# Root and reciprocal as per-token columns, between two layers and in a layer norm

## What was changed

Sums over channels become columns (one number per token, the token on the partition): the squares are the stationary side of the product, and a column of ones moves. Root and reciprocal then work on one column per tile; a diagonal of the reciprocals is multiplied by ones on TensorE to spread them over the partitions again. Between the layers the norm of a tile runs two tiles behind its combination (three before), its steps stand between the halves of the combination, and TensorE multiplies constants by the identity between the modulation products ahead of the combination. In the layer norm GpSimd's additions of squares go, the modulation products are placed anew, and the first row sum comes after four scaled groups.

```diff
@@ -456,6 +456,8 @@
 
             return (1, 4, 3, 6, 5, 7)[(out_step(mt, product) - 1) % 6]
 
+        LN_SCALED = 2 * KD + 1
+
         def row_done(l, k):
 
             return 28 * l + out_step(k % 4, 3 if k < 4 else 4)
@@ -501,6 +503,8 @@
         wdiag = scratch[:, 0:2 * NT * P].rearrange("p (c t n) -> p c t n", c=2, t=NT)
         xout = slot_span(0, NT * D).rearrange("p (t n) -> p t n", t=NT)
         gate_row = slot(14).rearrange("p (c n) -> p c n", c=2)
+        rdiag = scratch[:, 2 * HEADS * QK:2 * HEADS * QK + T].rearrange("p (t n) -> p t n", t=NT)
+        ndiag = [scratch[:, 2 * NT * P + b * P:2 * NT * P + (b + 1) * P] for b in range(2)]
         sq_sum = scratch[:, 0:T]
         sq_one = [scratch[:, T:2 * T], scratch[:, 2 * T:3 * T]]
 
@@ -787,6 +791,8 @@
                                          5: row_sum[:, 0, i, :], 6: row_sum[:, 1, i, :], 7: row_sum[:, 2, i, :]}[product]
                                 last = pe.matmul(PS[:, out_bank(mt, product), 0:SEG], left, right, start=(i == 0), stop=(i == 3))
                             last.then_inc(ev("wo_mm"), 1)
+                        if l == 1 and q == 0 and product == 1:
+                            mod_columns(5)
 
             pe.wait_ge(ev("params_in"), 16 * NPARAM)
             last = pe.transpose(PS[:, 5, 0:P], vrow[:, 0, :], ident)
@@ -1209,22 +1215,24 @@
                 if l == 0:
                     for n in range(4 * KD, 4 * KD + EARLY):
                         modulation(n)
-
-                def combine(s):
+                        for _ in range(2 if n < 4 * KD + EARLY - 1 else 6):
+                            pe.matmul(PS[:, 5, 0:256], ident, cst[:, 0:256], start=True, stop=True)
+
+                def combine(s, half):
 
                     t = TILES[s]
-                    pe.wait_ge(ring_full[SLOTS + t], back_full[l, t])
-                    pe.wait_ge(ev("wdiag"), 2 * NT * (l + 1))
-                    for half in range(2):
-                        i = 2 * s + half
-                        if i >= 3:
-                            pe.wait_ge(ev("comb"), 2 * NT * l + i - 2)
-                        for m in range(4):
-                            c = (4 * half + m) * P
-                            for a in range(2):
-                                last = pe.matmul(quad(4 + i % 3)[:, m, :], ygat[:, t, a, c:c + P], wdiag[:, a, t, :],
-                                                 start=(a == 0), stop=(a == 1))
-                        last.then_inc(ev("comb_mm"), 1)
+                    i = 2 * s + half
+                    if half == 0:
+                        pe.wait_ge(ring_full[SLOTS + t], back_full[l, t])
+                        pe.wait_ge(ev("wdiag"), 2 * NT * (l + 1))
+                    if i >= 3:
+                        pe.wait_ge(ev("comb"), 2 * NT * l + i - 2)
+                    for m in range(4):
+                        c = (4 * half + m) * P
+                        for a in range(2):
+                            last = pe.matmul(quad(4 + i % 3)[:, m, :], ygat[:, t, a, c:c + P], wdiag[:, a, t, :],
+                                             start=(a == 0), stop=(a == 1))
+                    last.then_inc(ev("comb_mm"), 1)
 
                 def tile_sum(s):
 
@@ -1232,14 +1240,21 @@
                         pe.wait_ge(ev("root"), ROOT[2] + s - 1)
                     if s < NT - 1:
                         pe.wait_ge(ev("h_c"), SETUP + s + 1)
-                        last = pe.matmul(PS[:, s % 2, 0:P], ones, hT[:, 0, cols(TILES[s])], start=True, stop=True)
+                        last = pe.matmul(PS[:, s % 2, 0:1], hT[:, 0, cols(TILES[s])], ones[:, 0:1], start=True, stop=True)
                     else:
                         for k in range(KD):
                             if k % 4 == 0:
                                 pe.wait_ge(ev("squared"), KD + s + 1 + k // 4)
-                            last = pe.matmul(PS[:, s % 2, 0:P], ones, hT[:, k, cols(TILES[s])],
+                            last = pe.matmul(PS[:, s % 2, 0:1], hT[:, k, cols(TILES[s])], ones[:, 0:1],
                                              start=(k == 0), stop=(k == KD - 1))
                     last.then_inc(ev("sumsq"), 1)
+
+                def spread(s):
+
+                    pe.wait_ge(ev("rms_d"), s + 1)
+                    if s >= 2:
+                        pe.wait_ge(ev("hn"), HN[2] + s - 1)
+                    pe.matmul(PS[:, 2 + s % 2, 0:P], ones, ndiag[s % 2], start=True, stop=True).then_inc(ev("rms_b"), 1)
 
                 def turn_x():
 
@@ -1270,13 +1285,20 @@
                     for s in range(NT):
                         combine_rows(s)
                     return
-                for s in range(NT + 2):
-                    if s < NT:
-                        combine(s)
+                for s in range(NT):
+                    combine(s, 0)
                     if s >= 2:
                         tile_sum(s - 2)
-                    if s >= NT - 1:
-                        modulation(4 * KD + EARLY + s - (NT - 1))
+                    combine(s, 1)
+                    if s >= 2:
+                        spread(s - 2)
+                modulation(4 * KD + EARLY)
+                tile_sum(NT - 2)
+                tile_sum(NT - 1)
+                spread(NT - 2)
+                modulation(4 * KD + EARLY + 1)
+                spread(NT - 1)
+                modulation(5 * KD - 2)
                 modulation(5 * KD - 1)
 
             moe(0)
@@ -1335,17 +1357,24 @@
             for j in range(KD):
                 ln_sums(cv, j, 2, "conv_v", conv_ops(j + 1))
             pe.wait_ge(ev("conv_v"), conv_ops(KD))
-            for n in range(6):
+            for n in range(3):
                 modulation(5 * KD + n)
-            for m in range(KD // 2):
-                pe.wait_ge(ev("conv_p"), adds(KD) + m + 1)
-                for b, c0, c1 in ((0, 0, SAMPLE), (5, CTX0, SPAN)):
-                    last = pe.matmul(PS[:, b, 0:c1 - c0], ones, cv2[:, 2 * m, c0:c1],
-                                     start=(m == 0), stop=(m == KD // 2 - 1))
-                last.then_inc(ev("ln_mm"), 1)
-                if m % 2 == 1:
-                    modulation(5 * KD + 6 + m // 2)
-            mod_columns(5)
+            pe.matmul(PS[:, 4, 0:NT], ident, scT[:, 0, 2:2 + NT], start=True, stop=False)
+            for k in range(KD):
+                pe.wait_ge(ev("ln_sq"), k + 1)
+                for t in range(NT):
+                    c0 = t * P if t < ST else CTX0
+                    last = pe.matmul(PS[:, 4, t:t + 1], cv2[:, k, c0:c0 + P], ones[:, 0:1],
+                                     start=False, stop=(k == KD - 1 and t == NT - 1))
+            last.then_inc(ev("ln_mm"), 1)
+            for n in range(3, 5):
+                modulation(5 * KD + n)
+            pe.wait_ge(ev("ln_d"), LN_SCALED)
+            for t in range(ST):
+                pe.matmul(quad(0)[:, t, :], ones, rdiag[:, t, :], start=True, stop=True)
+            pe.matmul(quad(2)[:, 0, :], ones, rdiag[:, ST, :], start=True, stop=True).then_inc(ev("ln_mm"), 1)
+            for n in range(5, 8):
+                modulation(5 * KD + n)
             project_out(1, lambda i: cvn[:, i, :], lambda i: cvn[:, 4 + i, :])
             moe(1)
 
@@ -1458,20 +1487,27 @@
             def norm_tiles():
 
                 act.activation(tick[:, 3:4], eps, ACT.Sqrt)
-                for s in range(NT + 2):
-                    if s < NT:
-                        for half in range(2):
-                            ks = slice(4 * half, 4 * half + 4)
-                            act.wait_ge(ev("comb"), 2 * s + half + 1)
-                            ins = act.activation(hT[:, ks, cols(TILES[s])], xT[:, ks, cols(TILES[s])], ACT.Square)
-                            if half == 1 or s == NT - 1:
-                                ins.then_inc(ev("squared"), 1)
+                def squares(s, half):
+
+                    ks = slice(4 * half, 4 * half + 4)
+                    act.wait_ge(ev("comb"), 2 * s + half + 1)
+                    ins = act.activation(hT[:, ks, cols(TILES[s])], xT[:, ks, cols(TILES[s])], ACT.Square)
+                    if half == 1 or s == NT - 1:
+                        ins.then_inc(ev("squared"), 1)
+
+                def root(s):
+
+                    act.wait_ge(ev("sumsq"), s + 2)
+                    act.activation(ss[:, 1, s:s + 1], PS[:, s % 2, 0:1], ACT.Sqrt, bias=eps, scale=1.0 / D) \
+                        .then_inc(ev("root"), 1)
+
+                for s in range(NT):
+                    squares(s, 0)
                     if s >= 2:
-                        act.wait_ge(ev("sumsq"), s)
-                        if s >= 4:
-                            act.wait_ge(ev("hn"), HN[2] + s - 3)
-                        act.activation(PS[:, 2 + s % 2, 0:P], PS[:, s % 2, 0:P], ACT.Sqrt, bias=eps, scale=1.0 / D) \
-                            .then_inc(ev("root"), 1)
+                        root(s - 2)
+                    squares(s, 1)
```

(116 more changed lines are left out.)

## What the kernel has to compute

```python
def rms_norm(x, g):
    xf = x.astype(jnp.float32)
    y = xf * lax.rsqrt(jnp.mean(xf * xf, axis=-1, keepdims=True) + EPS)
    return (y * g.astype(jnp.float32)).astype(x.dtype)

def layer_norm(x, g, b):
    xf = x.astype(jnp.float32)
    mu = jnp.mean(xf, axis=-1, keepdims=True)
    var = jnp.mean(jnp.square(xf - mu), axis=-1, keepdims=True)
    y = (xf - mu) * lax.rsqrt(var + EPS)
    return (y * g.astype(jnp.float32) + b.astype(jnp.float32)).astype(x.dtype)

def conformer_conv(h, w_in, dw, dw_b, ln_g, ln_b, w_out):
    a, g = jnp.split(h @ w_in, 2, axis=-1)
    u = a * jax.nn.sigmoid(g)
    u = depthwise_conv(u, dw, dw_b)
    u = layer_norm(u, ln_g, ln_b)
    return jax.nn.silu(u) @ w_out
```

## Where the time went without the edit

| | |
|---|---|
| device time, median of 3 | 1301.87 us |
| the profiled execution: time, span | 1299.99 us, 1298.2 us |
| TensorE products, share of the span | 91% |
| VectorE | 47% |
| GpSimd | 32% |
| ScalarE | 29% |
| mean granted TensorE clock | 0.96 |
| chain that ended last: TensorE, DMA | 66%, 13% |

### Profiler output for the unedited kernel

One profiled execution on the slowest core, in us unless ns is written; L12 is line 12 of the kernel. 1 busy time (PEld: TensorE's weight loads), 2 busy tenths in 40 slices (PEclk: granted clock), 3 DMA queues, 4 the chain that ended last, 5 costly groups with the idle time before them and its releaser, 6 DMA issues.

```text
span 1298.2 us, 20841 instructions
## 1 busy us (share of the span) xinstructions
PE 1179.0 (91%) x6709; PEld 745.4 (57%) x6710; DVE 605.4 (47%) x1381; ACT 381.2 (29%) x786; POOL 420.7 (32%) x617
## 2 busy tenths in 40 slices
PE   6999998989999679999876899999799599999994
PEld 4666797656567445555443666666377355555542
DVE  3120253678676612222111649999785522222226
ACT  2120037656512401111111336665523111111111
POOL 0300010350000024444332449988600144444430
PEclk9999999979999879999998899999899799999997
DMA  9776551010042899999997951110863899999977
GB/s 376 251 290 247 198 195 34 3 66 1 1 98 114 310 372 417 423 423 422 424 423 287 317 185 65 65 66 33 263 206 119 334 380 411 363 419 423 422 282 280
DMA packets 106986, 324.84 MB, mean 250 GB/s; under 512 B 22709, under 2 KB 56475, under 8 KB 84387
## 3 DMA queue, kind: packets, MB, share of 16 engines
q1 hardware_dynamic: 88720, 290.52, 58.0%
q0 software_dynamic: 12144, 21.91, 4.8%
q10 hardware_dynamic: 6051, 11.45, 2.4%
HBM read 314.01 MB, written 26.58 MB: 262 GB/s over the span
## 4 chain that ended last, share of the span: by engine, by line
PE 66%; DMA 13%; SPq 7%; DVE 7%; issue 3%; ACT 3%; POOL 1%; ACTq 0%; POOLq 0%; DVEq 0%
PE PS L1153 13%; PE PS L1297 10%; PE PS L832 9%; PE PS L788 9%; PE PS L1175 6%; SPq L609 3%; DMA ring<-in_ada_w 3%; PE PS L1022 3%; PE PS L1138 3%; PE PS L721 2%; SPq L612 2%; DMA ring<-in_moe_w_down 2%; DMA ring<-in_moe_w_up 2%; DMA arena<-in_moe_w_up 2%; DVE arena L1784 2%
## 5 line engine op out<-in xcount | busy, mean ns | idle before, releaser
L1784 DVE TENSOR_TENSOR arena<-arena,PS 128x128 f32<-128x128 f32 (+3 forms) x109 | 40.2, 385 | 273.9 <-ACT arena L1675 272.7
L1297 PE MATMUL PS<-arena,ring 128*128 128x320 f32 x512 | 141.9, 438 | 4.9 <-issue 4.0
L832 PE MATMUL PS<-ring,arena 128*128 128x256 f32 (+1 forms) x640 | 143.0, 377 | 1.7 <-ACT arena L1487 1.7
L2633 POOL TENSOR_TENSOR arena<-arena 128x655 f32<-128x655 f32 x91 | 129.8, 1426 | 42.8 <-ACT arena L1747 29.7
L1153 PE MATMUL PS<-arena 128*64 128x256 f32 x1152 | 133.2, 382 | 8.5 <-DMA arena<-in_moe_w_up 7.5
L1153 PE MATMUL PS<-ring,arena 128*64 128x256 f32 x1056 | 126.3, 391 | 9.5 <-DMA ring<-in_moe_w_up 7.8
L832 PEld LDWEIGHTS PS<-ring,arena 128*128 128x128 f32 x640 | 116.7, 193 | 28.7 <-issue 14.5
L788 PE MATMUL PS<-arena,ring 128*128 128x320 f32 x448 | 123.8, 439 | 5.1 <-ACT arena L1762 4.8
L1297 PEld LDWEIGHTS PS<-arena,ring 128*128 128x128 f32 x512 | 97.9, 192 | 49.1 <-issue 10.5
L2385 DVE SCALAR_TENSOR_TENSOR PS<-arena,vecT,PS 128x655 f32<-128x655 f32 x124 | 112.1, 904 | 4.2
L788 PEld LDWEIGHTS PS<-arena,ring 128*128 128x128 f32 x448 | 86.2, 193 | 42.7 <-issue 7.6
(11 more groups left out here) (356 smaller groups left out, 1563.1 us busy)
## 6 DMA issues: line engine op xcount, KB each, us to landing
arena<-in_moe_w_up SPq DMA_DIRECT2D x68, 1024.0 KB, 14.6
ring<-in_moe_w_up SPq DMA_DIRECT2D x60, 1024.0 KB, 14.5
ring<-in_ada_w SPq DMA_DIRECT2D x42, 1024.0 KB, 9.6
arena<-in_moe_w_down SPq DMA_DIRECT2D x34, 1024.0 KB, 17.3
ring<-in_moe_w_down SPq DMA_DIRECT2D x30, 1024.0 KB, 16.0
arena<-y_rows ACTq DMA_DIRECT2D x10, 1024.0 KB, 8.8
ring<-in_od_w_in SPq DMA_DIRECT2D x16, 512.0 KB, 6.3
ring<-in_ev_w_in SPq DMA_DIRECT2D x7, 1024.0 KB, 15.9
```

Source lines behind the costliest of these rows:

```text
L832: last = pe.matmul(z_bank(i)[:, 0:n], hT[:, k, t * P:t * P + P], w[:, k, 0:n], start=(k == 0), stop=(k == KD - 1))
L1297: last = pe.matmul(PS[:, 2 * a + n, 0:SEG], w[:, k, a, :], hT[:, k, n * SEG:(n + 1) * SEG], start=(k == 0), stop=(k == KD - 1))
L1784: return dve.tensor_tensor(out, a, b, op)
L2633: pool.tensor_tensor(acc, acc, prod[:, i % PRODS, :], ALU.add).then_inc(ev("conv_p"), 1)
```

## Expected

The prediction took what TensorE waits for as the bound at both places. 3.7 us won between the layers less 0.8 lost in the projection gave about 2.9 us, so 1299.0 us, range 1295.5 to 1302.5.

## Measured

The kernel now needs 0.8% more time.

The kernel after takes 1313.28 us (1312.45 to 1315.83, four runs) against 1302.0 us, the median of four runs of the kernel before: the ratio is 1.008, with a 95% interval of 1.0059 to 1.01, so it is 11 us slower. The profiled execution has a span of 1314.0 us and is the slowest of the four; before, the profiled execution was the fastest.

The account below looks back on a forecast made before the run.

Parts of the forecast that it names:

- a gain of 3.7 us: Between the layers: norm steps started earlier shorten TensorE's 4.02 us wait; at most 4.0 us can be won, 3.7 taken.
- the floor: Between the layers: normed tiles done near 735.6, so the landing of the last modulation's weights limits the gain to 4.0 us.
- scaling 0.9 us earlier: Layer norm: the 3.37 us wide reciprocal goes, column products are added; scaling starts near 928.1 against 929.0.
- the size of the column products: Layer norm: 40 column products take about 9.7 us, from five of the same form in 1.21 us, ending near 925.1.
- 0.8 us lost: Projection: GpSimd's later weight sums overlap three row sums; emptying starts near 946 against 944.5, a loss of about 0.8 us.
- a seventh step: Projection: its seventh step needs a bank VectorE has emptied, after four row sums of 2.1 us each.
- The strongest way to slower: Small steps hold the norm between layers at its old end; late sums cost the projection 3 us: 1305 us; slower 0.13.

## Looking back

### Why the prediction was wrong

**The main cause.** The kernel became 11 us slower (ratio 1.008), and the largest part of that hangs on where the modulation products stand: the change put the last three of the layer norm's eight behind the spreading of the reciprocals. GpSimd's sums of the projection's weights wait for the last modulation, since the first of them is written where that one's weights lie, and so they started at 933.15 us, 27.4 us behind the last tap sums of the convolution, where it had been 13.5 (924.93, behind 911.45). There they ran beside VectorE's sums of the projection's rows: three of these took 8.57 us, 2.86 each, against 4.29 us, 1.43 each, in a kernel where GpSimd had finished. VectorE therefore emptied the projection's first bank late, and TensorE stood for 7.67 us and started again at a granted clock of 0.50. With all eight modulations put ahead of the column products, and nothing else changed, the kernel took 1306.2 us in place of 1313.3, and the wait was gone. The second cause are the 40 column products, 14.87 us, in which the granted clock fell from 1.00 to 0.50: with the pairs of squares added on GpSimd again, and 20 left, the kernel took 1309.6 us, and with both mended 1300.2 us. With the whole of the layer norm's part undone it took 1299.1 us. So columns in the layer norm, mended, won nothing that these runs show: against the kernel before the two ratios are 0.9979 (0.9966 to 0.9992) with them and 0.9973 (0.996 to 0.9985) without.

**Between the layers: a gain of 3.7 us, right in size.** The prediction took the landing of the last modulation's weights as the floor, with the norm done ahead of it. TensorE did start the odd layer 3.57 us earlier, 0.43 us behind the end of that modulation; but those 0.43 us were still the norm's, whose last tile ended at 735.95 where 735.6 was forecast, and no wait for a landing stands there. With this part of the change alone the kernel took 1299.1 us against 1302.2, a gain of 3.1 us (ratio 0.9973, 0.996 to 0.9985). That this comes near 3.7 is in part luck. One thing was overlooked: the clock fell in the pause of 4.02 us (0.72 from 736.5 to 740, 0.50 from 740 to 744), and the odd layer's first 64 records took 19.64 us; without the pause, at 1.00, they took 17.48. So 5.5 us were won up to the end of the projection, of which about 2 were given back behind it; the two amounts nearly cancel.

**Layer norm: scaling 0.9 us earlier, wrong.** The step that failed was the size of the column products, 9.7 us from 0.121 us a record. That record came from a place where the clock was at 1.00. It fell to 0.50 in the column products' own stretch: they took 14.87 us, and the two modulations behind them 3.64 us, where two took 1.92 at 1.00 between the layers. From the last tap sums to the start of scaling it took 24.65 us, against 17.57 before and 16.7 predicted.

**The projection: 0.8 us lost, the term that most of the loss hangs on.** The mechanism was seen: weight sums later, beside the row sums, and a seventh step that needs an emptied bank. The term was mis-sized. The row sums were priced at what they took before, 2.1 us, which was already a mixture of sums beside GpSimd and sums alone; the last three, beside it throughout, took 2.86. The two small steps ahead of them, the coefficient and its difference, have no term in the sum; they took 0.41 and 0.15 us before and 1.27 and 2.37 now. From scaling to emptying it took 21.8 us in place of the 17.9 that the prediction's times make; and as this came on top of the late scaling, TensorE waited 7.67 us, where the prediction saw little slack and a loss of 0.8.

**What VectorE and GpSimd do to each other.** Over the runs, the last three row sums took 8.57, 10.74 and 10.73 us in the three kernels where they fell beside GpSimd's weight sums, and 4.29, 4.30 and 4.29 in the three where GpSimd had finished. The instructions that stretched are those with two inputs in SBUF: row sums, diagonals (0.82 us alone, 2.99 beside a weight sum), the coefficient and its difference; and the weight sums beside them took up to 3.58 us in place of 2.34. The scaling, with one input in PSUM, took 3.26 us for eight instructions beside GpSimd and 3.27 without it. The Trainium skill, page "SBUF — State Buffer", section "SBUF: two separate sides", says that a VectorE instruction with two SBUF inputs and a GpSimd instruction that reads SBUF lock each other out, and that the one which starts second waits for the whole of the other. The traces agree: the smallest of these steps, the difference of 128 x 8, took 0.16 us without a weight sum and 2.37 beside one of 2.33 us, ending 0.03 us behind it.

**The sign.** The strongest way to slower was given as small steps that hold up the norm between the layers plus 3 us in the projection, 1305 us. Its second half came, nearly five times as large (about 14 us in place of 3); its first did not.

### What to carry to other kernels

Before moving a product, look for what waits on the counter that it raises: here three products of 0.9 us each on TensorE held back GpSimd's work, which then fell on a stretch where VectorE was on the critical path. A price read from a row holds at that row's clock and with the neighbours that it had; look at the granted clock and at GpSimd beside each row that a sum is built on. Sums as columns save work on VectorE and ScalarE (a reciprocal of 0.19 us in place of 3.37) but cost TensorE a load of 128 x 128 for each column (80 loads for 80 records here), so add before summing where an engine is free.

### What the runs showed of the hardware

A stretch of products that each move one column went with a fall of the granted clock from 1.00 to 0.50 in each of the six kernels that have one in the layer norm's place, the two with twenty products too, though TensorE was busy all through it by the records (2.00 of 2.00 us in each window of the kernel after). Products of 256 constant columns or modulation products between the groups did not hold it. Modulations alone (1.00 from 909 to 915, with all eight ahead of the columns) and the wide sums of before (1.00 from 913 to 925) did. At 1.00 ten records of column products took 1.17 to 1.28 us, at 0.50 2.13 to 2.30.

In the wait ahead of the combination, where the change put products of constants between the modulations, the granted clock stood at 1.00 from 703 to 714; before, it was at 0.61 from 703 to 707 and at 0.50 from 707 to 713. No run changed the constants alone.
